# A causal convolution of width 31, split over VectorE, ScalarE and GpSimd, moved whole to VectorE with PSUM accumulators

**Profiler page.** How to read it: one execution, slowest core, us unless ns; L and a number is a source line. 1 busy time by engine, 2 the same in 40 slices (tenths; PEclk the granted TensorE clock), 3 DMA queues, 4 the chain that set the end, 5 groups by cost and what they waited for, 6 DMA issues and landing times.

```text
span 1601.7 us, 19865 instructions
## 1 busy us (share of the span) xinstructions
PE 1514.8 (95%) x6922; PEld 1246.7 (78%) x6922; DVE 1294.4 (81%) x1018; ACT 1009.2 (63%) x830; POOL 155.0 (10%) x158
## 2 busy tenths in 40 slices
PE   7968999999986979999999999999999999999996
PEld 5856778887865768887887887888888888888885
DVE  5799755446599778889889889888888888888886
ACT  4674344434674537777767767767776776776774
POOL 2690100001294000000000000000000000000000
PEclk9988999999997979999999999999999999999999
DMA  9434465564533539999999998999999999999992
GB/s 350 153 105 158 157 198 184 197 195 146 184 132 105 184 105 332 377 347 332 385 349 339 375 368 314 370 378 320 365 371 324 363 369 325 363 377 318 366 377 103
DMA packets 189416, 446.91 MB, mean 279 GB/s; under 512 B 7136, under 2 KB 9232, under 8 KB 189376
## 3 DMA queue, kind: packets, MB, share of 16 engines
q1 hardware_dynamic: 188448, 444.10, 77.9%
q0 software_dynamic: 928, 2.28, 0.4%
HBM read 445.30 MB, written 1.05 MB: 279 GB/s over the span
## 4 chain that ended last, share of the span: by engine, by line
PE 76%; DVE 16%; issue 4%; ACT 3%; DVEq 0%; DMA 0%; SPq 0%; ACTq 0%
PE ps L1112 24%; PE ps L1114 24%; PE ps L1113 24%; DVE w_lo L708 6%; DVE conv_a L793 4%; PE ps L1355 2%; PE ps L1275 2%; ACT w_hi L444 2%; DVE x L1019 1%; DVE h L729 1%; DVE conv_b L822 1%; PE ps L1164 1%; DVE newton L723 0%; DMA gain<-in_l_norm 0%; ACT h L452 0%
## 5 line engine op out<-in xcount | busy, mean ns | idle before, releaser
L708 DVE TENSOR_TENSOR w_lo<-raw,w_hi 128x2048 fp32r<-128x2048 f32 x419 | 961.4, 2305 | 230.2 <-ACT w_hi L444 228.8
L444 ACT ACTIVATE w_hi<-raw 128x2048 fp32r<-128x2048 f32 x421 | 805.4, 1916 | 251.9 <-PE ps L1114 250.2
L1112 PE MATMUL ps<-w_hi,actT_hi 128*128 128x512 f32 (+1 forms) x1440 | 573.3, 398 | 50.4 <-DVE w_lo L708 45.4
L1114 PE MATMUL ps<-w_hi,actT_lo 128*128 128x512 f32 (+1 forms) x1440 | 563.8, 392 | 0.0
L1113 PE MATMUL ps<-w_lo,actT_hi 128*128 128x512 f32 (+1 forms) x1440 | 563.2, 391 | 0.0
L1112 PEld LDWEIGHTS ps<-w_hi,actT_hi 128*128 128x128 f32 x1440 | 274.2, 190 | 116.0 <-DVE w_lo L708 55.3
L1114 PEld LDWEIGHTS ps<-w_hi,actT_lo 128*128 128x128 f32 x1440 | 273.9, 190 | 57.6
L1113 PEld LDWEIGHTS ps<-w_lo,actT_hi 128*128 128x128 f32 x1440 | 274.4, 191 | 53.5
L1112 PE MATMUL ps<-w_hi,branch_hi 128*128 128x512 f32 x600 | 236.0, 393 | 3.6 <-DVE w_lo L708 2.2
L1113 PE MATMUL ps<-w_lo,branch_hi 128*128 128x512 f32 x600 | 233.9, 390 | 0.0
L1114 PE MATMUL ps<-w_hi,branch_lo 128*128 128x512 f32 x600 | 233.8, 390 | 0.0
(11 more groups left out here) (144 smaller groups left out, 529.1 us busy)
## 6 DMA issues: line engine op xcount, KB each, us to landing
raw<-in_l_moe_w SPq DMA_DIRECT2D x336, 1024.0 KB, 7.0
raw<-in_l_w_in SPq DMA_DIRECT2D x36, 1024.0 KB, 5.2
raw<-in_l_ffn_w SPq DMA_DIRECT2D x33, 1024.0 KB, 5.1
raw<-in_l_w_o SPq DMA_DIRECT2D x8, 1024.0 KB, 4.8
raw<-in_l_w_b SPq DMA_DIRECT2D x4, 1024.0 KB, 5.0
raw<-in_l_w_a SPq DMA_DIRECT2D x4, 1024.0 KB, 4.9
gain<-in_l_norm POOLq DMA_DIRECT2D x3, 512.0 KB, 4.8
x<-in_x SPq DMA_DIRECT2D x2, 512.0 KB, 5.8
```

The source lines that it names most:

```text
L444: nc.scalar.activation(w_hi[u.split][:, :], raw[u.raw][:, :], ACT.Copy).then_inc(unit_hi, 1)
L708: nc.vector.tensor_tensor(w_lo[u.split][:, :], raw[u.raw][:, :], w_hi[u.split][:, :], ALU.subtract).then_inc(unit_lo, 1)
L1112: mm(dst, act_hi, wh, start=start, stop=False)
L1114: return mm(dst, act_lo, wh, start=False, stop=stop)
```

**Timings so far.**

| what | value |
|---|---|
| time, median of 3 runs | 1603.99 us |
| profiled execution, its own span | 1601.7 us |
| TensorE busy in the span | 1514.8 us (95%) |
| VectorE busy | 1294.4 us (81%) |
| ScalarE busy | 1009.2 us (63%) |
| GpSimd busy | 155.0 us (10%) |
| 120 taps of VectorE (L793), 128x256 | 90.8 us, 822 ns each in the mean |
| 120 adds of GpSimd (L431), 128x256 | 126.2 us, 1090 ns each |
| 124 products of ScalarE (L498), 128x256 | 58.5 us, 508 ns each |
| the stage of the convolution, layer 0 | 56.8 to 139.7 us of the span |
| the same, layer 1 | 432.6 to 515.3 us |
| TensorE's longest wait for a split (L708) in layer 0's stage | 12.1 us |

**Task.**

```python
def token_mixer(h, w_in, conv_a, conv_a_bias, ln_a_g, ln_a_b, w_a, conv_b, w_b, w_o):
    z = h @ w_in
    a_val, a_gate, s_b, s_c, s_x, g_a, g_b = jnp.split(z, splits, axis=-1)
    a = a_val * jax.nn.sigmoid(a_gate)
    a = causal_dwconv(a, conv_a) + conv_a_bias          # width 31, 512 channels
    a = jax.nn.silu(layernorm(a, ln_a_g, ln_a_b))
    y_a = a @ w_a
    u = causal_dwconv(s_c * s_x, conv_b)                # width 3
    y_b = (s_b * u) @ w_b
    merged = jax.nn.sigmoid(g_a) * y_a + jax.nn.sigmoid(g_b) * y_b
    return merged @ w_o

for layer in range(2):
    x = x + token_mixer(rmsnorm(x, norm1[layer]), ...)
    h = rmsnorm(x, norm2[layer])
    x = x + (swiglu(h, ...) if layer == 0 else moe_ffn(h, ...))
return rmsnorm(x, final_norm)
```

**Patch.** VectorE now convolves all four tiles, 124 taps a layer, and GpSimd and ScalarE lose their part. The accumulators of tiles 0 and 1 lie in PSUM bank 5, those of tiles 2 and 3 in bank 4; only the last tap writes to `conv_a` in SBUF. So that these two banks are free for that time, the chunks of `z` go through other banks (`Z_BANKS`), the mean and the variance through the two halves of bank 4 (`LN_BANK`), the two branch products through the banks of `YB_BANKS` and `YA_BANKS`, and two of the transposes change places. The number of taps behind each split changes from 8, 6, 6, ... and 10 to 10, 10, 13, 13, ... The matmul of the mean waits for the sum alone, no longer for the product of the other branch (`ub_ready`). The core of the diff:

```diff
-        DVE_TILES = NC // 2
-        ACT_TAPS = KA * (NC - DVE_TILES)
-        TAP_SLOTS = TT * D // SEQ
-        TAPS_PER_UNIT = TAP_SLOTS - 1
-
-        def tap(n):
-            return h.rearrange("p t d -> p (t d)")[:, SEQ * (n % TAP_SLOTS):SEQ * (n % TAP_SLOTS + 1)]
+        def transpose_bank(r, t):
+            return 6 - 2 * t if r in (1, 4) else 4 + 2 * t
+        Z_BANKS = (0, 2, 4, 0, 2, 0, 2, 0, 2)
+        LN_BANK, CONV_BANK = 4, 5
+        YB_BANKS, YA_BANKS = (0, 6), (2, 4)
...
@@ GpSimd
-                for n in range(ACT_TAPS):
-                    c = DVE_TILES + n % (NC - DVE_TILES)
-                    acc = conv_a[:, c, :]
...
-                        eng.tensor_tensor(acc, acc, tap(n), ALU.add).then_inc(tap_added, 1)
...
@@ ScalarE
-                        nc.scalar.activation(tap(n), convin_a[:, c, k:k + SEQ], ACT.Copy,
-                                             scale=params[l][:, k * NC + c:k * NC + c + 1]).then_inc(tap_ready, 1)
...
                 for j in range(8, 12):
                     hi(Unit(U + j))
-                    taps(TAPS_PER_UNIT)
...
@@ VectorE
-                taps = [(k, c) for k in range(KA) for c in range(DVE_TILES)]
+                taps = [(k, c) for k in range(KA) for c in range(NC)]
...
                         if not mine:
+                            eng.wait_ge(c_ready, TT * (l + 1))
                             eng.wait_ge(convin_a_ready, TT * (l + 1))
                             eng.wait_ge(params_ready, 2)
                         if k:
-                            eng.wait_ge(conv_a_dve, len(taps_all) * l + len(mine) + 1 - DVE_TILES)
+                            eng.wait_ge(conv_a_dve, len(taps_all) * l + len(mine) + 1 - NC)
                         src = convin_a[:, c, k:k + SEQ]
                         w = par[:, k * NC + c:k * NC + c + 1]
+                        acc = ps[:, (CONV_BANK, LN_BANK)[c // 2], SEQ * (c % 2):SEQ * (c % 2) + SEQ]
                         if k == 0:
-                            ins_ = nc.vector.tensor_scalar(conv_a[:, c, :], src, w, par[:, BIAS + c:BIAS + c + 1],
+                            ins_ = nc.vector.tensor_scalar(acc, src, w, par[:, BIAS + c:BIAS + c + 1],
                                                            ALU.mult, ALU.add)
                         else:
-                            ins_ = nc.vector.scalar_tensor_tensor(out=conv_a[:, c, :], in0=src, scalar=w,
-                                                                  in1=conv_a[:, c, :], op0=ALU.mult, op1=ALU.add)
+                            ins_ = nc.vector.scalar_tensor_tensor(out=acc if k < KA - 1 else conv_a[:, c, :], in0=src,
+                                                                  scalar=w, in1=acc, op0=ALU.mult, op1=ALU.add)
...
-                conv_taps(8)
+                conv_taps(10)
                 lo(Unit(U + 9))
                 product(S_X, v_tok, gates[:, :, 0:BANK], c_ready, v_ready)
-                conv_taps(6)
+                conv_taps(10)
                 for j in range(10, U_WB):
                     lo(Unit(U + j))
-                    conv_taps(6 if j < 14 else 10)
+                    conv_taps(13)
...
-                eng.wait_ge(tap_added, ACT_TAPS * (l + 1))
...
@@ TensorE
                 z(G0 + 1)
+                eng.wait_ge(gate_ready, 4 * l + 1)
                 z(G0 + 2)
-                eng.wait_ge(gate_ready, 4 * l + 1)
-                up_unit(Unit(U + 2 * NZ - 2), 0, 2 * ((NZ - 1) % 3), TT)
+                eng.wait_ge(gate_ready, 4 * l + 2)
+                up_unit(Unit(U + 2 * NZ - 2), 0, Z_BANKS[NZ - 1], TT)
                 eng.wait_ge(ln_sum_ready, 2 * l + 1)
-                eng.wait_ge(ub_ready, TT * l + 1)
-                mm(ps[:, 6, 0:SEQ], mean_of[:, :], ln_sum[:, :], start=True, stop=True).then_inc(mean_done, 1)
-                up_unit(Unit(U + 2 * NZ - 1), 1, 2 * ((NZ - 1) % 3), TT)
+                mm(ps[:, LN_BANK, 0:SEQ], mean_of[:, :], ln_sum[:, :], start=True, stop=True).then_inc(mean_done, 1)
+                up_unit(Unit(U + 2 * NZ - 1), 1, Z_BANKS[NZ - 1], TT)
```

**Estimate beforehand.** VectorE was taken to set the time where the change acts: 77.4 us a layer against 80.3, up to 5 us won with the mean, 2 to 3 taken back. Likeliest gain 7 us in all: 1597 us, range 1583 to 1611.

**After the run.** The edit hardly moved the run time (-0.39%).

The changed kernel takes 1596.26 us, the median of 5 runs (1595.52 to 1596.69), against 1602.46 us of the kernel before in the same runs (1601.82 to 1604.07). The ratio is 0.9961, 95% interval 0.9948 to 0.9973: 6.2 us or 0.4% faster. The profiled execution spans 1594.3 us, 7.4 us less.

What follows compares the result with a forecast made beforehand.

Steps and rivals of the forecast that it cites:

- 124 taps without GpSimd cost about as much as 62 beside it: VectorE, first tap to end of the sum over channels: 77.4 us a layer against 80.3, about 3 us won.
- GpSimd's half of the convolution was paid for by VectorE: Convolution on VectorE: beside a working GpSimd ten taps take 8.83 us, a split 2.83; without it 4.04 and 2.28.
- a risk of 0.065 us more, 1613 us: VectorE's 248 taps: a PSUM accumulator might add some 0.065 us to each, 16 us, giving 1613 us.
- TensorE will be in time for the mean over channels: Mean after the sum: TensorE, late before, no longer holds the subtraction until 139.66 us; up to 5 us won.
- TensorE pauses some 9 us ahead of the mean: Ahead of the mean over channels, TensorE stands idle some 9 us; after such a pause its clock was 0.66.
- its clock takes back 2 to 3 us a layer: Unit behind the mean: TensorE's lowered clock may make it need 10 us, losing 2 to 3 of the up to 5 won.
- The total: Whole kernel: likeliest gain 2 to 5 us a layer, 7 us in all, giving 1597 us.

**Why the time was right, and which reason was too narrow.**

**The main cause.** The kernel is 6.2 us faster because VectorE, in each of the two layers, now does twice as many taps (multiply-adds of 128x256, one per tile and tap of the convolution) in a little less time: from its first tap to the end of the sum over channels it needs 76.0 us instead of 80.3 us. The old taps read both operands from SBUF, were held up by GpSimd's adds and started every 0.88 us; either of the change's two sides, GpSimd idle or the accumulators in PSUM, brings them to 0.39 us. The change takes both, pays for the first with twice as many taps, and so keeps only the small difference. All four corners were measured:

| taps of VectorE, start to start | GpSimd adding | GpSimd idle |
|---|---|---|
| accumulator in SBUF | 0.88 us (before) | 0.396 us (changed kernel, accumulators moved to SBUF) |
| accumulator in PSUM | 0.392 us (changed kernel, 60 adds a layer put back) | 0.392 us (changed kernel) |

In times: with the accumulators in PSUM and the banks and waits changed for that, but the work still split over three engines, the kernel took 1577.2 us against 1601.45 us (ratio 0.9846, interval 0.983 to 0.9862). With the whole convolution on VectorE it took 1596.26 us with PSUM accumulators and 1596.28 us with SBUF accumulators. So of the 24 us that this half of the change brings (1601.45 - 1577.2), moving the other half of the taps gives some 19 back (1596.26 - 1577.2, from two sets of runs), and about the measured 6.2 us are left.

**That 124 taps without GpSimd cost about as much as 62 beside it.** Right, and the sum with it. Forecast for one layer: 77.4 us from the first tap to the end of the sum over channels, against 80.3 us before; measured 76.0 us. The taps came to 48.8 us instead of 49.6 (four at 0.45, 120 at 0.392), the short convolution to 4.2 instead of 4.8, the nine splits (VectorE's subtractions that give the low parts of the weights) to 19.8 instead of 19.9.

**That GpSimd's half of the convolution was paid for by VectorE.** Right for the kernel before: with the adds left out there, ten taps took 4.05 us instead of 8.83 us, ScalarE's products going on. But as the reason why the changed kernel's taps are fast it was too narrow, for they are just as fast with 60 adds a layer of GpSimd beside them (thirteen in 5.09 us against 5.10). The step that failed is the one that put the slow taps down to a working GpSimd alone, wherever VectorE's operands lie, and that looked for the effect of PSUM accumulators only in the cost of a single tap: mainly as a risk of 0.065 us more, 1613 us. That cost did not show (0.392 us against 0.396 us in SBUF), and beside GpSimd the PSUM accumulators save 0.49 us per tap. That the number still came out is in part luck: the changed kernel needs only one of the two reliefs, and GpSimd's absence, which the sum counted, is one. A row of the trace before could have shown the other: a product with one operand in PSUM took 1.27 us for two beside a busy GpSimd and 1.28 us beside an idle one.

The Trainium skill's page "SBUF — State Buffer", section "SBUF: two separate sides", has a rule that fits. VectorE and GpSimd share one pair of SBUF ports under an exclusive lock, which a VectorE instruction needs when it runs in a 2-port mode or, against a GpSimd instruction that reads SBUF, when it has two SBUF inputs: whichever starts first holds the pair for its whole instruction and the other is blocked, while VectorE's own pair never waits. The traces agree: beside GpSimd's adds the same multiply-add starts every 0.87 us with both inputs in SBUF and every 0.39 us with one of them in PSUM. GpSimd's side agrees too: in the profile its add took some 0.92 us beside the old taps, 0.73 us beside taps with PSUM accumulators, and 2.78 us where it met a split, an instruction of 2.6 to 2.8 us with both inputs in SBUF.

**That TensorE will be in time for the mean over channels.** Right: VectorE's subtraction of the mean started at 134.10 instead of 139.66 us, 5.6 us sooner, where up to 5 were forecast.

**That TensorE pauses some 9 us ahead of the mean, and that its clock takes back 2 to 3 us a layer.** Right in kind, too large. TensorE stood still for 7.9 us ahead of the mean, and its granted clock (the share of full speed) in the window from 123 to 135 us was 0.66. Behind the mean TensorE's matmuls show 0.43 us per step (1.2 GHz) until 137.05 us and 0.23 us (2.4 GHz) from 137.36 us on. The weight unit behind the mean took 7.4 us (133.50 to 140.85), not 10. Of the 5.6 us in layer 0, 4.4 were left at VectorE's reciprocal (148.38 to 143.95 us), which waits, through ScalarE, for TensorE's variance behind that unit, and of 5.4 in layer 1, measured from each kernel's own first tap, 3.6: 1.1 and 1.8 us were taken back, as waits of the reciprocal that the kernel before did not have (1.07 us in layer 0, 1.73 us in layer 1).

**The total.** Forecast were 2 to 5 us a layer and 7 in all. In the profiled executions layer 1's first tap comes 5.1 us sooner (432.60 to 427.54 us) and the merge behind layer 1's mixer 9.5 us sooner (540.25 to 530.77 us). Of these, 7.4 are left at the end of the span: about 1 went in the first gather of the experts' rows, whose 32 small matmuls on TensorE ran for 6.46 us at a granted clock of 0.57 instead of 5.57 us at 0.67, and about 1 behind the issue of the last store (4.0 us to the end of the span instead of 3.0). The prediction had no term for what follows the mixers. So 6.2 us came close to 7 because the stage won a little more than forecast and some was lost behind it. Why the granted clock was lower there, and the end of the last store later, was not tried.

**What to carry to other kernels.**

When VectorE and GpSimd work side by side and VectorE's instructions take twice their time, look first at where VectorE's two operands lie: moving one of them to PSUM, with the banks and waits changed for it, took this kernel's taps from 0.88 to 0.39 us and 24 us off its time, and GpSimd could keep its half. Before work is taken from an engine because it disturbs another, compare instructions of the same trace that the disturbance does and does not touch; here one product in the trace before showed that an operand in PSUM was enough. And when a change has two sides that cure the same thing, measure each alone: their gains don't add up.

**What the runs showed of the hardware that was not expected.**

- A multiply-add of 128x256 on VectorE with its accumulator read from and written to PSUM is as fast as in SBUF: 0.392 against 0.396 us from start to start.
- A single-input first tap is not: four with their output in PSUM took 1.79 us, four with input and output in SBUF 1.29 us. Beside GpSimd's adds the SBUF form lost that lead: four such products of the short convolution took 2.72 us from the first start to the next instruction, against 1.05 us with GpSimd idle.
- What GpSimd's adds cost VectorE is a delay per instruction, not a rate: a tap with both inputs in SBUF lost 0.48 us (0.88 instead of 0.396), and a split of 128x2048 with both inputs in SBUF, over five times as long, at most 0.6 us (2.28 to 2.92 instead of 2.29).
